# Seven-product FFN: two of four weight sums by accumulating DMA and two on VectorE, signs turned to plain sums, two plain column pairs first

**Profile.** How to read it: one execution, slowest core, us unless ns; L and a number is a source line. 1 busy time by engine, 2 the same in 40 slices (tenths; PEclk the granted TensorE clock), 3 DMA queues, 4 the chain that set the end, 5 groups by cost and what they waited for, 6 DMA issues and landing times. The chain is left out here.

```text
span 2665.7 us, 50729 instructions
## 1 busy us (share of the span) xinstructions
PE 2488.1 (93%) x19573; PEld 2346.5 (88%) x19573; DVE 1749.6 (66%) x2614; ACT 1096.3 (41%) x2074; POOL 1009.2 (38%) x937
## 2 busy tenths in 40 slices
PE   5999999998999879999969999999999989699998
PEld 5899999995557879999969999999979969699998
DVE  6998525546664699862599882467546566998723
ACT  3554424114443445442445452334344444454422
POOL 3556103023331365620265630165245533656201
PEclk8999999999999989999989999999999999899999
DMA  3233432348894123343123343223210133133431
GB/s 98 80 96 96 121 85 65 80 129 286 301 306 151 48 64 96 96 120 90 29 79 96 96 124 87 64 65 88 65 34 2 33 105 92 50 95 107 112 87 45
DMA packets 315918, 264.16 MB, mean 99 GB/s; under 512 B 10984, under 2 KB 288693, under 8 KB 315688
## 3 DMA queue, kind: packets, MB, share of 16 engines
q1 hardware_dynamic: 304176, 223.03, 28.4%
q0 software_dynamic: 11536, 38.28, 4.3%
HBM read 251.71 MB, written 9.56 MB: 98 GB/s over the span
## 5 line engine op out<-in xcount | busy, mean ns | idle before, releaser
L750 PE MATMUL ps<-x_part_hi,part_hi 128*128 128x272 f32 x2240 | 660.6, 295 | 90.6 <-DVE part_lo L795 70.4
L750 PE MATMUL ps<-x_part_hi,part_lo 128*128 128x272 f32 x2240 | 654.0, 292 | 0.0
L750 PE MATMUL ps<-x_part_lo,part_hi 128*128 128x272 f32 x2240 | 650.7, 290 | 0.0
L506 DVE TENSOR_TENSOR w_lo<-w_raw,w_hi 128x1024 fp32r<-128x1024 f32 (+1 forms) x154 | 225.8, 1466 | 493.4 <-ACT w_hi L499 488.0
L750 PEld LDWEIGHTS ps<-x_part_hi,part_hi 128*128 128x128 f32 x2240 | 427.5, 191 | 103.0 <-DVE part_lo L795 72.4
L499 ACT CAST w_hi<-w_raw 128x1024 fp32r<-128x1024 f32 (+1 forms) x154 | 182.1, 1182 | 605.1 <-PE ps L534 546.0
L750 PEld LDWEIGHTS ps<-x_part_lo,part_hi 128*128 128x128 f32 x2240 | 428.5, 191 | 0.0
L750 PEld LDWEIGHTS ps<-x_part_hi,part_lo 128*128 128x128 f32 x2240 | 427.5, 191 | 0.0
L795 DVE TENSOR_TENSOR part_lo<-w_pair,part_hi 128x512 fp32r<-128x512 f32 x320 | 329.7, 1031 | 45.4 <-ACT part_hi L788 43.4
L1381 POOL TENSOR_TENSOR xT<-xT,rstd_rows 128x272 f32<-128x272 f32 x96 | 84.4, 909 | 696.5 <-DVE rstd_rows L1406 696.5
L795 DVE TENSOR_TENSOR part_lo<-w_sums,part_hi 128x512 fp32r<-128x512 f32 x240 | 260.7, 1086 | 20.0 <-ACT part_hi L788 19.3
(11 more groups left out here) (565 smaller groups left out, 5031.3 us busy)
## 6 DMA issues: line engine op xcount, KB each, us to landing
w_raw<-in_ffn_w_down_dram SPq DMA_DIRECT2D x64, 704.0 KB, 4.8
w_pair<-in_ffn_w_gate_dram SPq DMA_DIRECT2D x80, 512.0 KB, 4.5
w_pair<-in_ffn_w_up_dram SPq DMA_DIRECT2D x80, 512.0 KB, 4.9
v_pages<-in_cache_a_v_dram POOLq DMA_DIRECT2D x128, 256.0 KB, 4.5
w_raw<-in_c_w_in_dram SPq DMA_DIRECT2D x33, 512.0 KB, 4.0
k_pages<-in_cache_a_k_dram SPq DMA_DIRECT2D x64, 256.0 KB, 4.4
k_pages_raw<-in_cache_a_k_dram SPq DMA_DIRECT2D x64, 256.0 KB, 4.3
w_raw<-in_ab_w_in_dram SPq DMA_DIRECT2D x25, 512.0 KB, 4.0
```

The lines of the kernel that those rows point to most:

```text
L506: e.tensor_tensor(w_lo[:, n % 2, 0:nk * P], raw[:, n % RAW, 0:nk * P], w_hi[:, n % 2, 0:nk * P].bitcast(F32), ALU.subtract).then_inc(sem(" ...
L750: mm = e.matmul(ps[:, bank, 0:TH], w[:, k * P:(k + 1) * P], x[:, k, :], start=idx < 4 and k == 0 and w is wh and x is xp_hi[idx], stop=k = ...
```

**Starting point.**

| | before |
|---|---|
| median time, us | 2672.76 (2671.29 to 2673.73) |
| profiled execution's own time, us | 2667.47 |
| its span, us | 2665.7 |
| mean granted TensorE clock | 0.974 |
| TensorE (PE) busy | 2488.1 us, 93% |
| VectorE (DVE) busy | 1749.6 us, 66% |
| ScalarE (ACT) busy | 1096.3 us, 41% |
| GpSimd (POOL) busy | 1009.2 us, 38% |
| PE busy in 60 to 90 us (start of the products, first FFN) | 17.78 of 30 us, granted clock 0.74 |
| PE busy in 920 to 950 us (second FFN) | 14.92 of 30 us, granted clock 0.77 |
| PE busy in 1330 to 1360 us (third FFN) | 14.98 of 30 us, granted clock 0.77 |
| PE busy in 2260 to 2290 us (fourth FFN) | 14.98 of 30 us, granted clock 0.72 |

**Task.**

```python
def rmsnorm(x, g):
    xf = x.astype(jnp.float32)
    y = xf * lax.rsqrt(jnp.mean(xf * xf, axis=-1, keepdims=True) + NORM_EPS)
    return (y * g.astype(jnp.float32)).astype(x.dtype)

def swiglu(x, w_gate, w_up, w_down):
    return (jax.nn.silu(x @ w_gate) * (x @ w_up)) @ w_down
...
        hdn = rmsnorm(x, gains[0])
        x = x + 0.5 * rmsnorm(swiglu(hdn, ffn_w_gate[layer, 0], ffn_w_up[layer, 0], ffn_w_down[layer, 0]), gains[1])
```

**Modification.** Gate and up now take two column pairs plainly (8 units in place of 4), and 18 weight pairs in place of 20 go through the seven products. GpSimd does no arithmetic in this stage. The signs of the activation parts are turned (some by multiplying with negated gains), so that the weight sums are plain additions: two of the four are made by DMAs that GpSimd issues and that add one SBUF region onto another (`accum_op=ALU.add`), the other two on VectorE (`dve_t2`, `dve_t4`). For this each pair is loaded as three transfers: two column halves of 512 KB, stored apart, and one quarter of 256 KB a second time, into the place that the first sum is accumulated in. The four activation sums move from GpSimd to VectorE, and the preparation of the activation parts is laid between the splits of the plain units. The order of instructions follows.

```diff
-HP = KF // 2 - 1
-WP = 2 * HP
+STD = 2
+WP = 2 * (KF // 2 - STD)
 LATE = 10
+DMA_SUMS = ()
...
-                gemm(f"gate_up{l}{w}", "gate_up", 1, KD, gate_up)
+                gemm(f"gate_up{l}{w}", "gate_up", STD, KD, gate_up)
...
-            steps = [("gate", 0), *(("xn", x) for x in range(2 * KD)), ("up", 0), ("hidden", 0), ("low", 0)]
-            steps += [*(("x_part", n) for n in range(3)), ("gate", 1), *(("part", q) for q in range(3))]
-            steps += [("x_part", 3), ("part", 3), ("x_part", 4), ("part", 4)]
+            steps = [("gate", 0), ("up", 0), *(("xn", x) for x in range(KD)), ("hidden", 0), ("low", 0), ("gate", 1), ("up", 1)]
+            steps += [*(("xn", x) for x in range(KD, 2 * KD)), ("hidden", 1), ("low", 1), *(("x_sum", n) for n in range(4))]
+            steps += [("gate", 2), ("up", 2), *(("x_part", n) for n in range(3)), ("hidden", 2), ("low", 2)]
+            steps += [("part", 0), ("t2", 0), ("part", 1), ("gate", 3), ("part", 2), ("x_part", 3), ("part", 3), ("t4", 0)]
+            steps += [("x_part", 4), ("part", 4)]
             for q in range(PROD * WP):
                 p, idx = q // PROD, q % PROD
...
+        def home(g, p):
+
+            return (p + (g["first"] % RAW == 2)) % 2
+
+        def short(c):
+            return 4 <= c < 8
+
+        SLOTS = [(c, s) for c in range(KF + 4) for s in range(RING - short(c))]
+        slot_of = [s for _, s in SLOTS]
+        before_of = [[y for y in range(q) if slot_of[y] == slot_of[q]] for q in range(PROD * WP)]
+        assert len(SLOTS) == PROD * WP, len(SLOTS)
+
         def part_rows(ap):
...
+            for i in range(STD):
+                for j in range(4):
+                    sp_unit(e, g, i, j)
+            of = (rows(io["ffn_w_gate"][l, w]), rows(io["ffn_w_up"][l, w]))
+
+            def raw_free(slot):
+                e.wait_ge(sem("w_lo_ready"), g["first"] + 4 * (STD - 1) + (slot - g["first"]) % RAW + 1)
+
+            for p in range(WP):
+                x, at = home(g, p), (STD + p // 2) * 2 * P
+                m1, m2 = slice(at, at + P), slice(at + P, at + 2 * P)
+                if p >= 2:
+                    wait_step(e, "vector", f, "part", PROD * (p - 1) - 1)
+                if p < 2:
+                    raw_free(2 * x + 1)
+                e.dma_start(w_pair[x][:, 1, :, :], of[p % 2][:, :, m2]).then_inc(sem(f"w_pair{p % 2}"), 16)
+                if p < 2 and x:
+                    e.wait_ge(sem("unit_done"), g["first"] + 4 * STD - 1 + (1 if g["first"] % 2 else 0))
+                e.dma_start(part_rows(w_sums[x][:, 0, :]), of[p % 2][:, 0:KH, m2]).then_inc(sem(f"w_pair{p % 2}"), 16)
+                if p < 2:
+                    raw_free(2 * x)
+                e.dma_start(w_pair[x][:, 0, :, :], of[p % 2][:, :, m1]).then_inc(sem(f"w_pair{p % 2}"), 16)
             for j in range(4):
-                sp_unit(e, g, 0, j)
...
         def pair_landed(e, f, p):
-            e.wait_ge(sem(f"w_pair{p % 2}"), 32 * ((WP * f + p) // 2 + 1))
+            e.wait_ge(sem(f"w_pair{p % 2}"), 16 * W_LOADS * ((WP * f + p) // 2 + 1))
+
+        W_ADDS = 2
+
+        def added(e, f, p, n):
+            e.wait_ge(sem(f"w_added{p % 2}"), 16 * (W_ADDS * ((WP * f + p) // 2) + n))
 
         def pool_gate_up(e, g):
             f = ffn_of(g)
-
-            for n, (to, a, b, op) in enumerate(((2, 3, 6, ALU.add), (1, 2, 0, ALU.subtract), (3, 0, 3, ALU.subtract),
-                                                (5, 4, 1, ALU.subtract))):
-                wait_step(e, "vector", f, "xn", (7, 11, 11, 15)[n])
-                if n:
-                    wait_step(e, "gpsimd", f, "x_sum", n - 1)
-                e.tensor_tensor(x_sums[:, to, :, :], x_sums[:, a, :, :], x_sums[:, b, :, :],
-                                op).then_inc(sem("ffn_gpsimd"), did("gpsimd", "x_sum", n))
             for p in range(WP):
-                x = p % 2
-                if p == 1:
-                    e.wait_ge(sem("unit_done"), g["first"] + 4)
+                x = home(g, p)
                 pair_landed(e, f, p)
-                b11, b12, b21, b22 = (w_pair[x][:, k:k + KH, m:m + P] for k in (0, KH) for m in (0, P))
+                b11, b21, b12, b22 = (w_pair[x][:, c, k:k + KH, :] for c in range(2) for k in (0, KH))
                 t3, t2 = (part_rows(w_sums[x][:, y, :]) for y in range(2))
-                e.tensor_tensor(t3, b22, b12, ALU.subtract).then_inc(sem("ffn_gpsimd"), did("gpsimd", "w_sum", 4 * p))
-                wait_step(e, "gpsimd", f, "w_sum", 4 * p)
-                e.tensor_tensor(t2, t3, b11, ALU.add).then_inc(sem("ffn_gpsimd"), did("gpsimd", "w_sum", 4 * p + 1))
-                e.tensor_tensor(b12, b12, b11, ALU.subtract).then_inc(sem("ffn_gpsimd"), did("gpsimd", "w_sum", 4 * p + 2))
-                wait_step(e, "gpsimd", f, "w_sum", 4 * p + 1)
-                wait_step(e, "vector", f, "part", PROD * p + 1)
-                e.tensor_tensor(t2, b21, t2, ALU.subtract).then_inc(sem("ffn_gpsimd"), did("gpsimd", "w_sum", 4 * p + 3))
-
+                e.dma_start(t3, b22, accum_op=ALU.add).then_inc(sem(f"w_added{p % 2}"), 16)
+                e.dma_start(b12, b11, accum_op=ALU.add).then_inc(sem(f"w_added{p % 2}"), 16)
...
-            for j in range(2, 4):
+            for j in range(2, 4 * STD):
                 n = g["first"] + j
                 if j == (2 if s else 3):
                     e.wait_ge(sem("mean_ready"), s + 1)
-                pe_unit(e, n, 0, KD, hd_hi, hd_lo, 0, 4 + 2 * (j % 2), True, True,
+                if j >= 4:
...
-            summed = (None, 1, 2, 0, None, None, 3)[idx]
-            if summed is not None:
-                wait_step(e, "gpsimd", f, "w_sum", 4 * p + summed)
-            if q >= RING:
-                product_done(e, f, q - RING)
+            if idx == 1:
+                wait_step(e, "vector", f, "t2", p)
+            if idx in (2, 3):
+                added(e, f, p, 2)
+            if idx == 6:
+                wait_step(e, "vector", f, "t4", p)
+            if before_of[q]:
+                product_done(e, f, before_of[q][-1])
             else:
-                e.wait_ge(sem("unit_done"), g["first"] + (3 if q < (2 if last_slot(g) else 3) else 4))
-            e.copy(part_rows(ring_hi[last_slot(g)][q % RING][:, :]),
-                   weight_part(p % 2, idx)).then_inc(sem("ffn_scalar"), did("scalar", "part", q))
+                e.wait_ge(sem("unit_done"), g["first"] + 4 * STD - (1 if q < (2 if last_slot(g) else 3) else 0))
+            e.copy(part_rows(ring_hi[last_slot(g)][slot_of[q]][:, :]),
...
+        def dve_t2(e, g, p):
+            f, x = ffn_of(g), home(g, p)
+            added(e, f, p, 2)
+            if p < 2 and x:
+                e.wait_ge(sem("unit_done"), g["first"] + 4 * STD - 1 + (1 if g["first"] % 2 else 0))
+            e.tensor_tensor(part_rows(w_sums[x][:, 1, :]), part_rows(w_sums[x][:, 0, :]), w_pair[x][:, 0, 0:KH, :],
+                            ALU.add).then_inc(sem("ffn_vector"), did("vector", "t2", p))
+
+        def dve_t4(e, g, p):
+            f, x = ffn_of(g), home(g, p)
+            wait_step(e, "vector", f, "part", PROD * p + 1)
+            e.tensor_tensor(part_rows(w_sums[x][:, 1, :]), part_rows(w_sums[x][:, 1, :]), w_pair[x][:, 0, KH:KD, :],
+                            ALU.add).then_inc(sem("ffn_vector"), did("vector", "t4", p))
+
...
-                e.tensor_tensor(u_sum, p1_out[:, :], ps[:, bank + 1, 0:TH],
-                                ALU.add).then_inc(sem("ffn_vector"), did("vector", "u_sum", p))
+                wait_step(e, "vector", f, *(("sums", p - 1) if p else ("up", 2 * STD - 1)))
+                e.tensor_tensor(u_sum, ps[:, bank + 1, 0:TH], p1_out[:, :],
+                                ALU.subtract).then_inc(sem("ffn_vector"), did("vector", "u_sum", p))
...
             dve_split(e, first + 3, 0, KD)
             gate(0)
-            for h, parts in ((1, (3, 6)), (0, (0, 4))):
-                for k in range(KD):
-                    e.scalar_tensor_tensor(x_sums[:, parts[k // KH], k % KH, :], xT[:, k, half(h)], gain(l, n_pre, k),
-                                           rb[:, half(h)], ALU.mult, ALU.mult
-                                           ).then_inc(sem("ffn_vector"), did("vector", "xn", (1 - h) * KD + k))
             up(0)
+            dve_split(e, first + 4, 0, KD)
+            xn(2, 1, 0, 0, plus)
+            xn(0, 0, 0, KH, plus)
             hidden(0)
             low(0)
+            dve_split(e, first + 5, 0, KD)
+            gate(1)
+            up(1)
+            xn(6, 1, KH, 2 * KH, minus)
+            xn(4, 0, KH, 3 * KH, plus)
+            hidden(1)
+            low(1)
+            dve_split(e, first + 6, 0, KD)
+            for n, (to, a, b, op) in enumerate(X_SUMS):
+                wait_step(e, "vector", f, *(("xn", 2 * KD - 1) if n < 2 else ("x_sum", (0, 2)[n - 2])))
+                e.tensor_tensor(x_sums[:, to, :, :], x_sums[:, a, :, :], x_sums[:, b, :, :],
```

(151 more changed lines are left out.)

65 lines of the change are left out of this document (37 added, 28 removed).

**Estimate beforehand.** TensorE was taken to set the time where the change acts. Filled holes and slow starts (-107 us), added matmuls (+12) and stalls (+20) gave -75 us, 2598 us, range 2572 to 2650.

**Effect.** New time over old: 0.9829, so faster.

The kernel takes 2626.23 us, the median of four runs between 2625.39 and 2626.91; before, it took 2672.03 us over four runs. The ratio is 0.9829 with a 95% interval of 0.9812 to 0.9846: 45.8 us faster, or 1.7%. The forecast was 75 us faster, within a range that holds the result.

A forecast was written before the change was run, and what follows sets the result against it.

The forecast's parts named there:

- 20 us of stalls left over: At each FFN's entry to the products, 5 us of stalls were allowed to remain, 20 us in all.
- The hole: Before each FFN's first product TensorE idles, 17.15 us in the first, while VectorE makes activation parts; four plain units fill it.
- The added matmuls: TensorE gets 192 - 168 = 24 matmuls more per FFN, costing 3 us each FFN, 12 us in all.
- The slow start: After the hole, TensorE's lower clock fits 106 matmuls up to 90 us instead of 184, costing 9.7 us.
- The steady products: In the steady stretch, VectorE's two additions per pair (about 2 x 0.69 us) are repaid by seven faster low parts: no change.
- A DMA round trip that is too long: If accumulation overruns the 12 us pair-buffer refill, TensorE waits some 2.5 us on 72 pairs: about 2780 us; chance of slower 0.10.
- Who disturbs VectorE: In the steady stretch, VectorE's low parts should fall to 0.69 us without GpSimd beside it.

**Why the prediction was right in direction and too large in size.**

The kernel got 45.8 us faster, 1.7%; 75 us had been forecast, as 107 us of holes and slow starts filled, 12 us of added matmuls, and 20 us of stalls left over. The main cause of the measured outcome is that the hole at the entry to the products was filled, 57.1 us of idle time, while the products themselves went on to lose what they had lost before (61.7 us above 0.125 us per matmul before, 67.3 after). Where 2% is the line between the same and faster, 1.7% is the same, and to that outcome the forecast had given a chance of 0.03, which was too little.

**The hole: right.** It had been said that TensorE stands idle while VectorE makes the activation parts, and that four more plain units would cover this. In the traces the idle time before the first product went from 17.15 and three times 15.02 us to 1.16, 1.08, 1.08 and 1.81: 62.2 to 5.1 us, 57.1 gained. The forecast took 17.15 us for all four, 68.6 us, which is 6.4 too much. With the preparation put back behind all plain units the hole came back at 9.7 us and the kernel took 2648.8 us, 22.6 more. It came back shorter than it had been; in its trace VectorE makes the parts without GpSimd beside it (in the changed kernel three take 3.7 us where they took 9.3), but what shortens it was not taken apart.

**The added matmuls: right.** 96 more, 12 us at 0.125 us each.

**The slow start: the step that failed.** The forecast took all that was missing up to 90 us, 78 matmuls or 9.7 us per FFN, as the price of the lower clock after the hole, and so as gone with it; 5 us of stalls per entry were to come in its place. The trace of before has something else in that stretch of the first FFN: 36 matmuls at a distance of 0.227 us in place of 0.125, which is 3.7 us (22 of them behind the hole, 14 behind a later wait), and two waits behind the first product, 1.79 us for a low part and 3.38 us for an output sum. The second wait does not hang on the hole. In the old kernel without GpSimd's weight sums the hole stays and this wait is gone; in the changed kernel, without a hole, it stands at 3.4 us in each FFN, even with all weight sums left out. There VectorE is busy from 79.6 to 89.0 us in the first FFN but for 0.1 us, 5.1 us of it with the four activation parts that come after the first product; no run tested this as the cause. And the change brought a wait of its own. In three of four FFNs the first pair's last load is issued late, once the plain units have freed its place (in two of them when VectorE has split the last unit's weights, in the fourth FFN when TensorE has done the seventh unit), and two transfers then follow in a row, the load and the accumulating DMA; TensorE waits 5.06, 3.15 and 5.23 us before its second product. In the second FFN the granted clock is 1.00 from 930 to 937 us and 0.74 over the 13 us from 937 to 950, in which the wait lies; 24 matmuls in a row behind it start 0.227 us apart. With the DMAs of these first pairs left out the kernel took 2609.8 us, 16.4 less: that is the larger half of the missing 29 us. In all, the first 168 matmuls of the four FFNs lost 46.7 us above 0.125 us each, where they had lost 37.1: the 39 us counted as gone were not gained.

**The steady products: right as a sum, with both halves large and one term left out.** The forecast set the relief of VectorE by a quiet GpSimd against its two new additions, and expected nothing. The count of matmuls in the steady stretch, 90 to 120 us, is indeed 233 before and after, and behind the first two pairs the four FFNs lose 24.6 us before and 20.6 after. The term left out is the accumulating DMAs of the later pairs, some 6 us. Both sides of that sum can be measured, and they reach past the steady stretch into the entries. With GpSimd's weight sums left out the old kernel took 2615.2 us, 55.4 less. With all weight sums left out the new one took 2590.7, 35.6 less. The bill of the changed kernel splits into 16.4 us for the DMAs of the first pairs, 6.4 for those of all others, and 12.7 for VectorE's additions. So the change can be read as two parts: the rest of the structure, without any sums, gives 2615.2 - 2590.7 = 24.5 us, and the sums got 55.4 - 35.6 = 20 us cheaper. The 24.5 can be followed in the traces of the two kernels without sums: 51.2 us less idle time before the first products (56.2 to 5.0), 12 us of added matmuls, and 14.8 us more lost in the products, 13.5 of it the four waits of 3.4 us for the first pair's output sum. Summed over the four FFNs, the products lost 61.7 us above 0.125 us per matmul before, and 67.3 after. The traces then add up: -57.1 + 12.0 + 5.6 = -39.5 us, where the spans of the two profiled executions differ by 42.5; the other 3 us lie outside the products and were not followed.

**A DMA round trip that is too long: did not happen in the steady part.** The strongest way to a slower kernel was that the 12 us between a pair buffer's release and its next use would not hold the loads and the accumulation. The loads landed in 5.4 us in the middle and the later of the two accumulations in 4.6, and VectorE did wait for the DMA before 45 of 72 pairs, 65 us in all; the ring of parts absorbs nearly all of it. Leaving these DMAs out for the later pairs too, once those of the first pairs are out, gives only 6.4 us back. Where there was no ring ahead, at the first pair, the same length of chain stood in full view.

**Who disturbs VectorE.** Low parts with both inputs in SBUF took up to 1807 ns beside GpSimd and at most 696 without. An output sum that reads one input from PSUM took 425 ns in the middle before and 434 after, so GpSimd did not touch it. The Trainium skill, "SBUF — State Buffer", section "Who interferes with whom", states this: on VectorE a `tensor_tensor` with both inputs in SBUF contends with GpSimd's reads, one with at most one such input does not. The trace agrees. Two accumulating DMAs issued by GpSimd for each pair left the low parts at 688 ns; two GpSimd additions instead brought them to 903 and 840 ns, and the kernel to 2633.3 us, 7.0 more. That the two additions hurt so little while four sums cost 55 us was not taken further; where between them the loss sets in stays open.

**What to carry to other kernels.**

Before a stretch of missing work is put down to one cause, list its waits one by one: here a wait that did not hang on the hole hid in what was read as a slow clock, and the change brought another one. A chain of transfers that a ring hides in the steady state stands uncovered at the first round; look at when the first load may start. And to price a side task such as sums on a second engine, leave it out in the old kernel and in the new: here that showed 55 and 36 us, which a mere look at the unchanged steady rate would have called nothing.

**What the runs showed of the hardware.**

The accumulating DMA within SBUF takes about as long as a load: of the two issued in a row for each pair, 256 KB each, the first landed in 3.3 us and the second in 4.6 (medians), beside 4.5 us for 256 KB from DRAM. The clock fell around the 5.06 us wait, but matmuls at the slow distance of 0.227 us also appeared where the products' longest wait was 3.4 us: 22 of them in a row behind that wait in the first FFN of the changed kernel without any weight sums, none behind the same wait in the first FFN of the changed kernel itself. What lets it fall is not settled by these runs.
